# Two products of a spectral multiplication move from VectorE to GpSimd in a long convolution

**Profile.** The page is one execution under the profiler, slowest core; times in us unless marked ns, Lnnn a source line. Parts: engine busy times, 40 slices in busy tenths (PEclk is TensorE's granted clock), DMA queues, the critical chain, the costliest instruction groups (busy, mean ns, idle before and its releaser), DMA issues.

```text
span 3368.4 us, 56032 instructions
## 1 busy us (share of the span) xinstructions
PE 3247.8 (96%) x23252; PEld 2997.1 (89%) x23252; DVE 2115.9 (63%) x3187; ACT 1764.2 (52%) x2691; POOL 635.9 (19%) x260
## 2 busy tenths in 40 slices
PE   6999999999999889999999999999999999999999
PEld 6888999998888789999998886989999979899897
DVE  7755966657776557946655656575655456755554
ACT  4534556654454545566655555455456445555462
POOL 0001986650000005976620000000000000000000
PEclk8979999999999999999999999999999999999999
DMA  7533554458887434544455654423444733244355
GB/s 260 175 126 113 184 177 142 144 178 277 278 274 250 152 112 148 184 160 144 141 193 193 200 191 159 150 104 129 175 148 159 192 124 110 88 175 172 125 177 137
DMA packets 265519, 565.82 MB, mean 168 GB/s; under 512 B 15470, under 2 KB 94002, under 8 KB 264498
## 3 DMA queue, kind: packets, MB, share of 16 engines
q1 hardware_dynamic: 265268, 562.25, 49.5%
HBM read 561.16 MB, written 1.05 MB: 167 GB/s over the span
## 4 chain that ended last, share of the span: by engine, by line
PE 84%; DVE 7%; ACT 3%; DMA 2%; POOL 2%; issue 1%; SPq 0%; DVEq 0%; ACTq 0%
PE ps L403 8%; PE ps L405 8%; PE ps L404 8%; PE ps L2097 7%; PE ps L2098 7%; PE ps L2099 7%; PE ps L2181 7%; PE ps L2182 7%; PE ps L2183 7%; PE ps L2147 3%; PE ps L433 3%; POOL uvr_split L2504 2%; DVE ring_split L502 2%; PE ps L435 2%; PE ps L559 1%
## 5 line engine op out<-in xcount | busy, mean ns | idle before, releaser
L2504 POOL TENSOR_TENSOR uvr_split<-uvr,high_split 128x1024 fp32r<-128x1024 f32 x172 | 423.9, 2468 | 1007.8 <-ACT high_split L2228 1007.8
L2099 PE MATMUL ps<-consts_sb_split,uvr_split 128*128 128x256 f32 x2048 | 570.8, 279 | 0.0
L2228 ACT ACTIVATE high_split<-uvr 128x1024 fp32r<-128x1024 f32 x342 | 361.0, 1056 | 232.7 <-PE ps L2183 175.0
L405 PE MATMUL ps<-uvr_split,ring_split 128*128 128x256 f32 x1680 | 471.2, 281 | 0.0
L502 DVE TENSOR_TENSOR ring_split<-big,high_split 128x2048 fp32r<-128x2048 f32 x111 | 251.8, 2268 | 243.1 <-ACT high_split L494 242.2
L502 DVE TENSOR_TENSOR ring_split<-big,hot_split 128x2048 fp32r<-128x2048 f32 (+2 forms) x111 | 248.6, 2240 | 247.9 <-ACT hot_split L494 247.2
L2098 PE MATMUL ps<-ht_split,high_split 128*128 128x256 f32 x1440 | 403.6, 280 | 0.0
L2182 PE MATMUL ps<-uvr_split,hot_split 128*128 128x512 f32 x1024 | 398.4, 389 | 0.0
L2097 PE MATMUL ps<-consts_sb_split,high_split 128*128 128x256 f32 x1376 | 393.1, 286 | 3.1 <-ACT big L545 1.6
L2099 PEld LDWEIGHTS ps<-consts_sb_split,uvr_split 128*128 128x128 f32 x2048 | 384.9, 188 | 0.0
L405 PEld LDWEIGHTS ps<-uvr_split,ring_split 128*128 128x128 f32 x1680 | 317.6, 189 | 0.0
(11 more groups left out here) (498 smaller groups left out, 8358.3 us busy)
## 6 DMA issues: line engine op xcount, KB each, us to landing
uvr<-peer_uv SPq DMA_DIRECT2D x512, 512.0 KB, 3.6
big<-mlp_w SPq DMA_DIRECT2D x32, 2048.0 KB
big<-w_in SPq DMA_DIRECT2D x26, 2048.0 KB
uvr<-mod_w SPq DMA_DIRECT2D x62, 512.0 KB, 6.4
big<-peer_w_q SPq DMA_DIRECT2D x8, 2048.0 KB
big<-hy_w_in SPq DMA_DIRECT2D x6, 2048.0 KB
big<-mod_w SPq DMA_DIRECT2D x18, 512.0 KB, 5.1
big<-mod_w SPq DMA_DIRECT2D x8, 1024.0 KB
```

What stands on the lines that cost most here:

```text
L405: m = mm(out, wl, x_high[:, k, :], start=False, stop=en)
L2099: return mm(out, w_low, x_high, start=False, stop=stop, **kw)
L2504: GE.tensor_tensor(expert_low(L, j), expert(L, j), expert_high(L, j).bitcast(F32), ALU.subtract)\
```

**Old kernel.**

- median time of 3 runs: 3376.86 us (3371.54 to 3381.0)
- time of the profiled execution: 3370.16 us
- its span: 3368.4 us
- TensorE (PE) busy: 3247.8 us, 96%
- VectorE (DVE) busy: 2115.9 us, 63%
- ScalarE (ACT) busy: 1764.2 us, 52%
- GpSimd (POOL) busy: 635.9 us, 19%
- chain that ended last: PE 84%, DVE 7%, ACT 3%, DMA 2%, POOL 2%

**Task.**

```python
def long_conv(u, spec, skip):
    L = u.shape[1]
    uf = u.astype(F32)
    y = jnp.fft.irfft(jnp.fft.rfft(uf, n=2 * L, axis=1) * spec, n=2 * L, axis=1)[:, :L]
    return (y + uf * skip.astype(F32)).astype(u.dtype)

def hyena_mixer(u, conv_w, spec, skip):
    u = short_conv(u, conv_w)
    v, x1, x2 = jnp.split(u, 3, axis=-1)
    z = x1 * long_conv(v, spec[:, 0], skip[0])
    return x2 * long_conv(z, spec[:, 1], skip[1])
```

**Change tried.** GpSimd forms the two products of the second half (Ur times Fi into `z.Y[:, 1]`, Us times Fr into the new tile `z.cross`, which lies where the padded input of the short convolution was). VectorE forms the two products of the first half, their sum, and the difference of GpSimd's two products. GpSimd's first product in each layer also waits for the first copy of the logits (L3159), which VectorE issues after it has read the padded input for the last time.

```diff
+            z.cross = at(pad_at + 2048, 1024).rearrange("p (k n) -> p k n", k=2)
...
                 VE.tensor_tensor(z.Y[:, 0], Ur, Fr, ALU.mult).then_inc(S["dve_step"], 1)
-                VE.tensor_tensor(z.Y[:, 1], Ur, Fi, ALU.mult).then_inc(S["dve_step"], 1)
                 VE.wait_ge(S["u_spectrum"], S.nth(VE, "u_spectrum", 2))
                 VE.tensor_tensor(z.t1, Us, Fi, ALU.mult).then_inc(S["dve_step"], 1)
-                VE.wait_ge(S["dve_step"], S.nth(VE, "dve_step", 3))
+                VE.wait_ge(S["dve_step"], S.nth(VE, "dve_step", 2))
                 VE.tensor_tensor(z.Y[:, 0], z.Y[:, 0], z.t1, ALU.add).then_inc(S["y_spectrum"], 1)
                 VE.wait_ge(S["y_spectrum"], S.nth(VE, "y_spectrum"))
-                VE.tensor_tensor(z.t1, Us, Fr, ALU.mult).then_inc(S["dve_step"], 1)
-                VE.wait_ge(S["dve_step"], S.nth(VE, "dve_step"))
-                VE.tensor_tensor(z.Y[:, 1], z.t1, z.Y[:, 1], ALU.subtract).then_inc(S["y_spectrum"], 1)
+                VE.wait_ge(S["cross_terms"], 2 * (2 * L + o + 1))
+                VE.tensor_tensor(z.Y[:, 1], z.cross, z.Y[:, 1], ALU.subtract).then_inc(S["y_spectrum"], 1)
...
+        def mixers_pool(L):
+            z = z2
+            for o in range(2):
+                Ur, Us, Fr, Fi = z.U[:, 0], z.U[:, 1], z.F[:, o, 0], z.F[:, o, 1]
+                if o == 0:
+                    GE.wait_ge(S["logits"], 2 * L + 1)
+                GE.wait_ge(S["u_spectrum"], S.nth(GE, "u_spectrum", 2))
+                GE.tensor_tensor(z.Y[:, 1], Ur, Fi, ALU.mult).then_inc(S["cross_terms"], 1)
+                GE.wait_ge(S["u_spectrum"], S.nth(GE, "u_spectrum", 2))
+                GE.tensor_tensor(z.cross, Us, Fr, ALU.mult).then_inc(S["cross_terms"], 1)
...
         def _(pool):
...
+            for L in range(DEPTH):
+                if stage(6 + L):
+                    mixers_pool(L)
```

**Forecast.** TensorE, busy for 96% of the span, was taken as the bound; 2 layers times 1.2 us of shorter waiting gave 2.4 us or 0.07%, so 3374.5 us was predicted, range 3369 to 3380 us.

**Effect.** New time over old: 1.0027, so close to no change.

The changed kernel took 3381.02 us (median of 12 runs, 3371.16 to 3388.44), the kernel before 3370.58 us beside it (12 runs, 3357.54 to 3381.0). The ratio is 1.0027 with a 95% interval from 1.0014 to 1.0039, that is 4.7 to 13.1 us more; the ratio is not simply the quotient of the two medians, which is 1.0031. The kernel became slower by a little, where a gain of 2.4 us was forecast.

A forecast was written before the change was run, and what follows sets the result against it.

The forecast's parts named there:

- the right bound: Whole kernel: TensorE bounds it, busy for 96% of the span, so only what shortens one of its waits can count.
- one product of 1.22 us fewer ahead of the sum: First convolution, each layer: the sum ends about 1.2 us earlier, and TensorE's wait shrinks from 3.1 to about 1.9 us.
- The step that failed: VectorE beside GpSimd: no slowing expected, since VectorE's operations beside GpSimd in the expert stage still took 1225 ns.
- The rival for a slower kernel: VectorE's three operations ahead of TensorE's wait double to 2.44 us; sum 2.5 us later per layer, about 3382 us; chance 0.06.
- That GpSimd would be done in time: First convolution: both products done near 2243.8, ahead of the sum; at 4.47 us each, near 2247.9, difference ending near 2249.1.
- That the second convolution would not matter: Second convolution: a linear-layer piece covers TensorE's waits; VectorE's saving falls into idle time, as the weight split waits 3.89 us.

**Why the prediction was wrong.**

The prediction named the right bound. TensorE is busy for 96% of the span, the change acts through one wait of TensorE, that for the sum of the first half of the spectrum, and one product of 1.22 us fewer ahead of the sum does shorten it: when GpSimd's two products were replaced by fills that read nothing, the wait fell from 3.1 to 2.0 us in the first convolution of each layer and the kernel ran at 0.9984 of the time before (0.9973 to 0.9995).

**The main cause of the slowdown.** While GpSimd formed a product of two tiles in SBUF, an operation of VectorE that reads two tiles in SBUF stood until the product was over; so did the clamp of the logits, and GpSimd stood in the same way for VectorE. In the first convolution the clamp took 2.28 us instead of 0.69 and the absolute value of the logits 3.29 instead of 1.22; in the second convolution the second product took 2.25 us and the sum 3.32 instead of 1.22. TensorE waits for that sum, and all the others come ahead of it on VectorE. Its waits there grew from 6.1 to 12.8 us; the saving of about 1.15 us per first convolution is already in that number. That this is the cause was shown from both sides: GpSimd's products added beside an untouched VectorE, with their results unused, raised the waits to 17.7 us and the time to a ratio of 1.0035; the changed program with fills in place of the products had waits of 4.1 us. Two other explanations fell. Late results of GpSimd were not the cost: with its products put off until after the sum, the sum was waited for 1.9 us per first convolution and the ratio was 1.0007 (0.9994 to 1.0021), although TensorE then waited for the second half. Nor was it the early start alone: with GpSimd started after the absolute value, the second product and the sum stood instead and the ratio was 1.0034. The 6.7 us more of waiting lie within the 4.7 to 13.1 us by which the kernel slowed. The four back transforms took another 2.6 us in the profiled executions, at a lower granted clock after the longer waits; with one execution of each kernel to compare, how much of this belongs to the change on average stays open.

**The step that failed** is the one that expected no slowing of VectorE. It took a VectorE operation of the expert stage that kept its 1225 ns as a sign that the two engines run beside each other undisturbed. That operation was never beside GpSimd. In the first expert stage of the kernel before, the two groups by line, with the first and last start at the right of the durations, are these; GpSimd is done before VectorE's group begins:

```profile
L2504 POOL TENSOR_TENSOR uvr_split<-uvr,high_split x86: 2363/2400/4472, 317.6 to 738.4; 128x1024 fp32r<-128x1024 f32 x86
...
L2415 DVE TENSOR_TENSOR uvr_split<-uvr,high_split x85: 1215/1225/1228, 744.1 to 1102.7; 128x1024 fp32r<-128x1024 f32 x85
```

An operation that did run beside GpSimd there is seen in the timeline of that stage:

```profile
601.04 2.39 POOL L2504 TENSOR_TENSOR uvr_split<-uvr,uvr_split 128x1024 fp32r<-128x1024 f32 x1 [1.32 <-ACT uvr_split L2228]
...
601.32 1.22 DVE L2384 TENSOR_TENSOR hot<-ps,uvr 128x1024 f32<-128x1024 f32 x1
```

It (L2384) has the same size and the same 1.22 us, but one of its two inputs is in PSUM (`ps`). So the operation that the prediction relied on ran alone, one that did run beside GpSimd has another kind of operands, and neither was the case that the change makes. In the prediction's sum this step put at nothing the 1.6 and 2.1 us by which the clamp and the absolute value were held up in each layer. The sign of the collision stood in the same rows: GpSimd's longest product in the expert stages took 4.47 us against a median of 2.40, and the prediction used this figure as an upper bound alone. Earlier in the stage VectorE has a few operations with both inputs in SBUF, one of which (L2349) falls beside GpSimd's products:

```profile
375.34 2.40 POOL L2504 TENSOR_TENSOR uvr_split<-uvr,high_split 128x1024 fp32r<-128x1024 f32 x1
...
375.43 4.47 DVE L2349 TENSOR_TENSOR big<-big 128x2048 f32<-128x2048 f32 x1
...
377.72 4.44 POOL L2504 TENSOR_TENSOR uvr_split<-uvr,uvr_split 128x1024 fp32r<-128x1024 f32 x1
```

VectorE's operation ends at 379.90 us, 2.16 us after GpSimd's first product (377.74 us), where one of its size that began ahead of GpSimd's (L2332) took 2.29 us; and GpSimd's next product, 4.44 us long, ends 2.26 us after VectorE's operation. So the trace of the kernel before already held the collision.

The Trainium skill has this as a rule: the page "SBUF — State Buffer", section "Who interferes with whom", states that a VectorE instruction with two SBUF inputs contends with a GpSimd instruction that reads SBUF and not with one that only writes it; the page's section "Summary: rules for kernel authors" adds that the second of the two to issue blocks until the first finishes. The runs agree: 3.29 us beside a product, 1.23 us beside a fill.

**The rival for a slower kernel** let the two engines slow each other on VectorE's two products and the sum, to 2.44 us each, and had a chance of only 0.06. Its 3382 us lie near the measured 3381.02 by luck: it added 5 us to the 3376.86 us of the three runs before, while the kernel before took 3370.58 us beside the changed one, so that the medians are 10.4 us apart. Its route was another one too. In the first convolution those three operations kept 1.22 us; the two operations on the logits ahead of them were stopped, because GpSimd's start condition lets it run there. The collision itself was its point, and it should have had far more than 0.06.

**That GpSimd would be done in time** was right, with less room than forecast in the second convolution. In layer 0 its products ended at 2252.84 us, 4.8 us before VectorE was ready for the difference at 2257.6, and in the second convolution at 2287.58, 1.1 us before the difference at 2288.69; TensorE never waited for the second half. **That the second convolution would not matter** was nearly right. VectorE's saving there was worth nothing, as expected (with one product gone, VectorE idled 1.09 us until ScalarE had copied the next part of the spectrum), but the sum came 3.1 us later after the first product's start (7.93 instead of 4.80 us), the piece of a linear layer that covers it leaves 2.2 us (from 2271.61 us, the sum's end before the change, to 2273.85), and TensorE waited 0.9 us where it had not waited.

**The range** of 3369 to 3380 us was built on three runs and on a saving alone; the measured median lies 1 us above it. The miss of the mechanism is larger than that: 2.4 us less were forecast, and the medians of the two kernels beside each other are 10.4 us apart, upwards.

**What to carry to other kernels.**

Before work moves from VectorE to GpSimd, list the VectorE operations that will run at the same moments, and look at where their operands lie: in these runs those with two SBUF inputs stood still while GpSimd formed a product of two SBUF tiles (3.29 us instead of 1.22), and so did a clamp with one SBUF input (2.28 instead of 0.69), while one with an input in PSUM did not (1.22 us). An undisturbed duration is evidence only if the timeline shows the two operations at the same time. A blocked operation appeared in these traces as a longer one and not as a wait, so compare the minimum and maximum of a group before any new wait is looked for.

**What was not expected of the hardware.**

- The two engines, with such operations queued, took turns, one instruction each: in the second convolution VectorE's first product, GpSimd's first, VectorE's second, GpSimd's second, VectorE's sum, so that the sum ended 7.93 us after the first product's start instead of 4.80.
- The clamp with one tile as input (0.69 us alone) was stopped as well, for 1.6 us beside a product, and a fill beside it took 1.50 us instead of 0.95. The section "Who interferes with whom" of the Trainium skill's page "SBUF — State Buffer" states that VectorE's 2-port modes, which tensor_scalar can enter, contend with GpSimd. The fill and the clamp agree, though no row says in which mode the clamp ran.
- After a wait of 5.53 us the back transform took 9.91 us in one layer and 8.55 in the other of the same execution, at granted clocks of 0.72 and 0.83 on average; after waits of 2.0 us, with the fills, it took 7.14 us in both layers. The length of the wait alone does not decide it: after waits of 3.06 and 3.02 us it took 7.15 and 8.83 us in the kernel before, and after 2.13 us it took 8.81 and 8.83 us where GpSimd's products ran beside an untouched VectorE.
